# Moving the bf16 transposes of one transformer layer from DMA to TensorE

### What does this kernel compute?

```python
hc = modulate(rmsnorm(ctx, norm_mix[l]), csh_a, csc_a)
hx = modulate(rmsnorm(x, norm_mix[l]), sh_a, sc_a)
qm, km, vm, om, gates, qa, ka, va = project_tokens(hx, w_in[l], qk_conv_w[l], qk_conv_b[l], gate_b[l])
hm, _, _ = mlstm_bidirectional(qm, km, vm, gates_x, st_f, st_b, True)
y_m = mlstm_merge(hm, om, mlstm_norm[l])          # normed heads * gain * sigmoid(o)
y_a = window_attention(apply_rope(qa, cos, sin) * attn_scale, apply_rope(ka, cos, sin), va,
                       ka_c, va_c, attn_sink[l])
x = x + g_a * (jnp.concatenate([y_m, y_a], axis=-1) @ w_out[l])
x = x + g_f * conv_glu(modulate(rmsnorm(x, norm_ffn[l]), sh_f, sc_f),
                       w_up[l], ffn_conv_w[l], ffn_conv_b[l], w_down[l])
return rmsnorm(x, final_norm)
```

### What does the change do?

All four kinds of DMA transpose are gone. In their place TensorE transposes 128x128 blocks with the identity into a PSUM bank as bf16, and a copy brings them to the tile that the DMA wrote before: keys in 5 groups of up to four tiles (krt, copied by ScalarE as kc; eight key buffers in place of two), queries for each of 16 tiles (qrt, qc), attention's results (yt, yc, ScalarE), gated results (ymt, copied by VectorE as ymc). GpSimd issues wqa once six tiles are normed, the first four wq once eight are, and the later quarters of w_ada once twelve are. SyncE's list is left with the loads and stores. All five lists are made anew, over the whole kernel; of the new ones only SyncE's is shown.

```diff
...
+KRG = [[2, 3, 4, 5], [6, 7, 8, 9], [0, 1], [10, 11, 12, 13], [14, 15, 16, 17]]
+KR_OF = {ti: gi for gi, tis in enumerate(KRG) for ti in tis}
...
-    "x": ("x", of("x")), "r": ("rope", range(4)), "l": ("late", [0]), "k": ("kr", of("kvg")), "q": ("qr", of("qa")), "p": ("yat", of("pv")),
-    "1": ("x1", of("n")), "y": ("ym", of("hb")), "F": ("fn", [0]), "Z": ("out", of("fin"))}
+    "x": ("x", of("x")), "r": ("rope", range(4)), "l": ("late", [0]),
+    "1": ("x1", of("n")), "F": ("fn", [0]), "Z": ("out", of("fin"))}
...
 SP_PLAN = (
-    "xxxxrxxkxkrkxxkxrxxqxrqkkxxqxqkkxxqkkqlqkqkqqkqqkqqkkqkqpkppppppppppppppp1yy1y1y1y1y11yy11y1yy1y1y11y1yy1FZZZZZZZZZZZZZZ"
-    "ZZ"
+    "xxxxrxxxrxxxrxxxrxxxxxl1111111111111111FZZZZZZZZZZZZZZZZ"
 )
...
-    krb = [at("krb%d" % i, [128, 128], BF16, blk(2) + 2048 + 256 * i) for i in range(2)]
+    krb = [at("krb%d" % i, [128, 128], BF16, blk(2 if i < 4 else 9) + 2048 + 256 * (i % 4)) for i in range(8)]
...
+    kr_buf = lambda ti: 4 * (KR_OF[ti] % 2) + KRG[KR_OF[ti]].index(ti)
+    kr_no = numbered([ti for ti in NO["kvg"] if ti >= NCT])
...
             elif kind == "slot":
                 T, kblk, _ = SLOTS[i]
                 b = double((kind, i), a_exp, n)
-                w.wait_ge(d_krb[krb_no[kblk] % 2], 16 * (krb_no[kblk] // 2 + 1))
-                w.wait_ge(d_qrb[T % 2], 16 * (T // 2 + 1))
+                w.wait_ge(a_kc, KR_OF[kblk] + 1)
...
+            elif kind == "krt":
+                b = single((kind, i), a_kc, n)
+                for ti in KRG[i]:
+                    if ti < NCT:
+                        w.wait_ge(v_krope, NO["kvg"][ti])
+                    else:
+                        w.wait_ge(g_krope, kr_no[ti])
+                w.wait_ge(v_cst, 1)
+                for s, ti in enumerate(KRG[i]):
+                    ins = e.transpose(psb(b)[:, s * 128:(s + 1) * 128], krb[kr_buf(ti)][:], identb[:])
+                ins.then_inc(p_krt, 1)
+            elif kind == "qrt":
+                b = single((kind, i), a_qc, n)
+                w.wait_ge(g_qrope, n)
+                for s in range(4):
+                    ins = e.transpose(psb(b)[:, s * 128:(s + 1) * 128], qrb[(n - 1) % 2][:, s * 128:(s + 1) * 128], identb[:])
+                ins.then_inc(p_qrt, 1)
+            elif kind == "yt":
+                b = single((kind, i), a_yc, n)
+                w.wait_ge(v_pv, n)
+                for s in range(4):
+                    ins = e.transpose(psb(b)[:, s * 128:(s + 1) * 128], yat[(n - 1) % 2][:, s * 128:(s + 1) * 128], identb[:])
+                ins.then_inc(p_yt, 1)
+            elif kind == "ymt":
+                b = single((kind, i), v_ymc, n)
+                w.wait_ge(a_y, n)
+                for s in range(4):
+                    ins = e.transpose(psb(b)[:, s * 128:(s + 1) * 128], ytm[:, s * 128:(s + 1) * 128], identb[:])
+                ins.then_inc(p_ymt, 1)
...
-                w.wait_ge(d_yat[T % 2], 16 * (T // 2 + 1))
-                w.wait_ge(d_ymT[m % 3], 16 * (m // 3 + 1))
+                w.wait_ge(a_yc, T + 1)
+                w.wait_ge(v_ymc, NO["ymt"][T])
...
+            elif stage == "kc":
+                tis = KRG[i]
+                w.wait_ge(p_krt, i + 1)
+                e.copy(kaT[:, tis[0] * 128:(tis[-1] + 1) * 128], psb(bank_of[("krt", i)])[:, 0:len(tis) * 128]).then_inc(a_kc, 1)
+            elif stage == "qc":
+                w.wait_ge(p_qrt, i + 1)
+                e.copy(ya[i][:].rearrange("p g t -> p (g t)"), psb(bank_of[("qrt", i)])[:, 0:512]).then_inc(a_qc, 1)
+            elif stage == "yc":
+                w.wait_ge(p_yt, i + 1)
+                e.copy(ya[i][:].rearrange("p g t -> p (g t)"), psb(bank_of[("yt", i)])[:, 0:512]).then_inc(a_yc, 1)
...
+            elif stage == "ymc":
+                n = NO["ymt"][i]
+                if n == 2:
+                    w.wait_ge(p_pv, NT)
+                if n > 3:
+                    w.wait_ge(p_out, NO["out"][(i + 3, 1)])
+                w.wait_ge(p_ymt, n)
+                e.tensor_copy(ymT[(n - 1) % 3][:].rearrange("p k t -> p (k t)"), psb(bank_of[("ymt", i)])[:, 0:512]).then_inc(v_ymc, 1)
...
-        for j in range(4, 6):
-            e.dma_start(out=wq[j][:], in_=wqk_d[j]).then_inc(wq_in(j)[0], 16)
-        e.dma_start(out=wqa[:], in_=wqa_d.rearrange("k p n -> p k n")).then_inc(d_wqa, 16)
-        for j in range(6, 8):
+        for j in range(4, 8):
             e.dma_start(out=wq[j][:], in_=wqk_d[j]).then_inc(wq_in(j)[0], 16)
...
+            elif stage == "l_wqa":
+                w.wait_ge(a_xn, 6)
+                e.dma_start(out=wqa[:], in_=wqa_d.rearrange("k p n -> p k n")).then_inc(d_wqa, 16)
             elif stage == "l_wq":
                 w.wait_ge(p_ada, 2)
+                w.wait_ge(a_xn, 8)
                 for j in range(4):
                     e.dma_start(out=wq[j][:], in_=wqk_d[j]).then_inc(wq_in(j)[0], 16)
             elif stage == "l_ada":
                 q, qu = QUARTERS[i]
+                w.wait_ge(a_xn, 12)
                 if i >= 2:
...
-                if m > 2:
-                    w.wait_ge(d_krb[(m - 1) % 2], 16 * ((m - 1) // 2))
+                if KR_OF[i] >= 2:
+                    w.wait_ge(p_krt, KR_OF[i] - 1)
                 w.wait_ge(v_krope, m)
-                e.tensor_tensor(krb[(m - 1) % 2][:], kt1[n % 2][:], kt2[n % 2][:], ALU.add).then_inc(g_krope, 1)
+                e.tensor_tensor(krb[kr_buf(i)][:], kt1[n % 2][:], kt2[n % 2][:], ALU.add).then_inc(g_krope, 1)
...
-            elif stage == "kr":
-                n = NO["kvg"][i]
-                if i < NCT:
-                    w.wait_ge(v_krope, n)
-                else:
-                    w.wait_ge(g_krope, kr_no[i])
-                e.dma_start_transpose(out=kaT[:, i * 128:(i + 1) * 128].unsqueeze(1), in_=krb[(n - 1) % 2][:]).then_inc(d_krb[(n - 1) % 2], 16)
-            elif stage == "qr":
-                n = NO["qa"][i]
-                w.wait_ge(g_qrope, n)
-                e.dma_start_transpose(out=ya[i][:], in_=qrb[(n - 1) % 2][:]).then_inc(d_qrb[(n - 1) % 2], 16)
-            elif stage == "yat":
-                n = NO["pv"][i]
-                w.wait_ge(v_pv, n)
-                e.dma_start_transpose(out=ya[i][:], in_=yat[(n - 1) % 2][:]).then_inc(d_yat[(n - 1) % 2], 16)
...
-            elif stage == "ym":
-                n = NO["hb"][i]
-                if n == 2:
-                    w.wait_ge(p_pv, NT)
-                if n > 3:
-                    w.wait_ge(p_out, NO["out"][(i + 3, 1)])
-                w.wait_ge(a_y, n)
-                e.dma_start_transpose(out=ymT[(n - 1) % 3][:], in_=ytm[:]).then_inc(d_ymT[(n - 1) % 3], 16)
...
```

More of the change, by code:

```diff
@@ L100 @@
 XS = list(range(2, 10)) + [0, 1] + list(range(10, NTT))
+SWEEP = range(NT - 1, -1, -1)
 NO = {k: numbered(v) for k, v in dict(
@@ L114 @@
     pv=range(NT),
+    krt=range(len(KRG)),
+    qrt=range(NT),
+    yt=range(NT),
+    ymt=list(SWEEP),
     kt=range(len(CH)),
@@ L150 @@
                                               r="spr", R="spr2", b="bkt", S="S", f="hf", h="hb", B="bst", O="out", T="tr2", d="down").items()}
-PE_STAGES.update({"u": ("upa", of("up")), "w": ("upv", of("up")), "g": ("gates", [1])})
+PE_STAGES.update({"j": ("krt", of("krt")), "Q": ("qrt", of("qrt")), "Y": ("yt", of("yt")), "m": ("ymt", of("ymt")), "u": ("upa", of("up")), "w": ("upv", of("up")), "g": ("gates", [1])})
 ACT_STAGES = {
+    "K": ("kc", of("krt")), "q": ("qc", of("qrt")), "p": ("yc", of("yt")),
     "x": ("sq", of("x")), "X": ("xn", of("x")), "t": ("mod", of("tr", lambda i: i[1] == 0)), "k": ("va", of("kvg")), "c": ("acc", of("conv")),
@@ L158 @@
 DVE_STAGES = {
+    "M": ("ymc", of("ymt")),
     "a": ("ada", of("ada")), "A": ("adar", of("adar")), "t": ("mod", of("tr", lambda i: i[1] != 0)), "k": ("kr", of("kvg")), "q": ("qr", of("qa")),
@@ L169 @@
     "y": ("og", of("hb")), "H": ("hp", of("hb")), "n": ("np", of("n")), "d": ("wdb", range(NCG)), "z": ("fp", of("fin")), "Z": ("fx", of("fin", by_act)),
-    "A": ("l_ada", of("adar")), "C": ("l_wq", [0]), "v": ("l_wv", [0]), "o": ("l_wo", [0]), "O": ("l_wout", [0, 1]), "u": ("l_up", range(NCG)),
+    "A": ("l_ada", of("adar")), "a": ("l_wqa", [0]), "C": ("l_wq", [0]), "v": ("l_wv", [0]), "o": ("l_wo", [0]), "O": ("l_wout", [0, 1]), "u": ("l_up", range(NCG)),
     "l": ("l_wdn", range(NCG))}
 SP_STAGES = {
-    "x": ("x", of("x")), "r": ("rope", range(4)), "l": ("late", [0]), "k": ("kr", of("kvg")), "q": ("qr", of("qa")), "p": ("yat", of("pv")),
@@ L174 @@
-    "1": ("x1", of("n")), "y": ("ym", of("hb")), "F": ("fn", [0]), "Z": ("out", of("fin"))}
+    "x": ("x", of("x")), "r": ("rope", range(4)), "l": ("late", [0]),
+    "1": ("x1", of("n")), "F": ("fn", [0]), "Z": ("out", of("fin"))}
 PE_PLAN = (
-    "a0t0t1a2k0k1t0t1k0k1c2c0q0t1t2t3t4q0q1k2k0k1q2k3t0t1q2q1k0q2k3q4c1c5c6t1t7t1t7c5c1q7q2q0k1k3s4q1s6t3s4t2s6t3t2s4k3q2q0k1"
-    "q3q1c2k0k3c0k1k3c2c0c1g3p4s6v2s6v0s4s6c1K0K2c3p4s6c0c1s4s6c2v0s4s6c1C4c0C4K2K3p6v2s4c1c0s4s6v2s4c1s6C4A0K2A3C4p6K1c2s4c1"
@@ L181 @@
```

(83 more changed lines are left out.)

### What does the profiler show before the change?

One profiled execution on the slowest core, in us unless ns is written; L12 is line 12 of the kernel. 1 busy time (PEld: TensorE's weight loads), 2 busy tenths in 40 slices (PEclk: granted clock), 3 DMA queues, 4 the chain that ended last, 5 costly groups with the idle time before them and its releaser, 6 DMA issues.

```text
span 941.5 us, 17656 instructions; the slowest of 8 cores (924.9 to 941.5 us)
## 1 busy us (share of the span) xinstructions
PE 822.3 (87%) x5658; PEld 449.1 (48%) x5658; DVE 594.6 (63%) x1180; ACT 469.9 (50%) x826; POOL 365.1 (39%) x450
## 2 busy tenths in 40 slices
PE   0164998989999955887999999999999999999996
PEld 0133545555554434554555554555545554455552
DVE  0032496878766777888866565556655566566676
ACT  0453664777867545898876420333302342223563
POOL 4132384658534547878640070033000150001334
PEclk9997898999999985999999999999999999999998
DMA  9999536469680154333467310162201431000223
GB/s 134 206 201 166 149 81 85 52 75 106 84 99 13 31 104 94 98 82 87 110 117 127 63 27 1 24 112 32 36 1 23 79 56 24 1 1 12 90 113 157
DMA packets 67850, 74.24 MB, mean 79 GB/s; under 512 B 32176, under 2 KB 51632, under 8 KB 67760
## 3 DMA queue, kind: packets, MB, share of 16 engines
q0 software_dynamic: 29696, 37.79, 28.3%
q1 hardware_dynamic: 38064, 35.32, 15.2%
...
## 4 chain that ended last, share of the span: by engine, by line
PE 74%; DMA 10%; DVE 5%; issue 4%; ACT 4%; POOL 2%; SPq 1%; POOLq 0%; DVEq 0%; ACTq 0%
PE pp L538 51%; PE pp L735 16%; DMA xbuf<-x 3%; PE pp L616 2%; PE pp L629 2%; DMA wada<-w_ada 2%; DMA ropet<-rope 1%; DMA xbuf<-ctx 1%; DMA adst<-w_ada 1%; ACT pT L849 1%; DMA kaT<-krb 1%; DVE sTm L1164 1%; PE pp L558 1%; DVE wout L1111 1%; DVE x L1203 1%
## 5 line engine op out<-in xcount | busy, mean ns | idle before, releaser
L538 PE MATMUL pp<-hxT,wub 128*128 128x410 bf16 (+3 forms) x1760 | 318.0, 337 | 3.0 <-ACT hxT L942 1.1
L538 PEld LDWEIGHTS pp<-hxT,wub 128*128 128x128 bf16 x1760 | 169.9, 98 | 144.1 <-issue 12.2
L962 ACT ACTIVATE fac<-pp,ffcw 128x410 f32<-128x410 f32 (+1 forms) x110 | 75.6, 688 | 161.1 <-PE pp L538 159.7
L1230 DVE SCALAR_TENSOR_TENSOR fac<-pp,ffcw,fac 128x410 f32<-128x410 f32 (+2 forms) x110 | 70.7, 643 | 108.3 <-ACT fac L962 108.1
L969 ACT ACTIVATE fac<-fac 128x410 f32<-128x410 f32 (+1 forms) x110 | 59.5, 543 | 111.7 <-DVE fac L1241 111.4
L1261 DVE TENSOR_TENSOR x<-pp,x 128x512 f32<-128x512 f32 x128 | 87.5, 687 | 37.9 <-PE pp L735 37.5
L735 PE MATMUL pp<-wdb,qT 128*128 128x512 bf16 x384 | 103.8, 379 | 0.0
L1374 POOL DMA_DIRECT2D wub<-w_up x22 | 12.3, 563 | 200.4 <-PE pp L538 193.5
L735 PE MATMUL pp<-wdb,kT 128*128 128x512 bf16 x320 | 89.9, 379 | 0.0
L849 ACT ACTIVATE pT<-pp 128x1024 bf16<-128x1024 f32 x78 | 77.2, 1025 | 19.6 <-PE pp L616 19.3
L1241 DVE SCALAR_TENSOR_TENSOR fac<-pp,ffcw,fac 128x410 f32<-128x410 f32 (+1 forms) x110 | 70.0, 637 | 1.4
...
## 6 DMA issues: line engine op xcount, KB each, us to landing
...
```

Source lines behind the costliest of these rows:

```text
L538: ins = e.matmul(ps1(b)[:, c0_:c0_ + n], lhs(k), rhs(k), start=(k == 0), stop=(k == KC - 1))
L962: e.activation(fac[f][:, 0:o1 - o0], ps1(bank_of[("upa", i)])[:, o0 - i0:o1 - i0], AF.Identity, bias=ffcw[:, c, 3:4], scale=ffcw[:, c, 1:2 ...
L1230: e.scalar_tensor_tensor(ac[:, s:m], ps1(bank_of[("upa", i)])[:, o0 - i0 - 1 + s:o1 - i0 - 1], ffcw[:, c, 0:1], ac[:, s:m], ALU.mult, ALU. ...
```

### How long did it take before?

| | before |
|---|---|
| time, median of 3 runs | 939.81 us (939.55 to 940.55) |
| profiled execution's own time | 943.05 us |
| its span on the slowest core (core 3) | 941.5 us |
| spans of the 8 cores | 924.9 to 941.5 us |
| TensorE busy | 822.3 us (87%) |
| VectorE busy | 594.6 us (63%) |
| ScalarE busy | 469.9 us (50%) |
| GpSimd busy | 365.1 us (39%) |
| the chain that ended last | TensorE 74%, DMA 10%, VectorE 5%, issue 4%, ScalarE 4% |

### What was predicted before the run?

It took TensorE as starved for token tiles up to about 100 us, with transfers alone on the chain. Terms -12 - 4 - 5 + 8 + 2 = -11, taken as -13 for the new orders, gave 927 us, 80% between 911 and 942.

### What happened to the run time?

Slower: a run takes 2.6% more time than it did.

The kernel after takes 964.13 us, the median of 4 runs (962.09 to 964.94), beside 939.68 us for the kernel before on the same chip: a ratio of 1.0261, with a 95% interval of 1.0236 to 1.0286. The profiled execution's own time is 963.66 us, its span 962.1 us on core 5 (948.2 to 962.1 over the eight cores).

What follows compares the result with a forecast made beforehand.

Steps and rivals of the forecast that it cites:

- The start: Up to about 100 us, TensorE starves for token tiles; of 18.9 us idle in two stretches, 12 us counted as won.
- 4 from the clock: 4 us more counted as won from TensorE's clock and the stretch behind the two early ones.
- 15 to 25: In the start, the last token tiles should come 15 to 25 us earlier.
- The gated results: First gated result waited 4.58 us for its transpose; TensorE and a copy should take about 1 us; 5 us counted won.
- The transposes on TensorE: 210 new transposes cost 14 us on TensorE; 82 for keys and queries mostly fall into idle time, about 8 us stay.
- 2 us for the copies: 37 copies on ScalarE, estimated 19 us and mostly hidden, and 16 on VectorE; charged 2 us.
- The rival that the prediction named: Middle bound by ScalarE and VectorE, all 53 copies on top of the path: 947 us; chance of slower overall 0.18.
- the 21 us as won: The rival's gain, set against about 28 us of copies on the path.
- 28 us for 53 copies: The rival's cost: all 53 copies on ScalarE and VectorE come on top of the path, about 28 us.
- The new orders: Orders made anew around the earlier data, over the kernel; they move the sum from -11 to -13 us.

### Why was the prediction wrong?

It forecast 927 us, faster, between 911 and 942, and the kernel takes 964.13 us, outside the range. The main cause is that the transposes left a queue where they were hidden and went to engines whose time is on the path there, and the new order added a stretch of attention by itself at half clock. Both were measured: with the kernel's old orders kept and only the transposes moved to TensorE, the time is already 1.84% over that of the kernel before (interval 1.08 to 2.6%; 2.61% for the whole change); and with 174 useless matmuls put into the stretch of attention by itself, the changed kernel takes 954.6 us instead of 964.1 (1.23% over the kernel before instead of 2.61%), at a granted clock of 0.97 instead of 0.69. The two shares are not simply added, since the orders differ.

- **The start: 12 us, and 4 from the clock, forecast as won.** This term failed. TensorE's idle time moved more than it went: TensorE was busier by 7.3 us in the two stretches from 60 to 100 us, and less busy by 4.5 us from 100 to 130 us (first before, then after):

```profile
100.00:130.00 30.00, 28.40 (x186) 15.61 (x183) 21.15 (x52) 23.48 (x40) 16.09 (x24) 1.00 0.49 125
100.00:130.00 30.00, 23.93 (x221) 14.70 (x220) 19.55 (x48) 20.07 (x36) 20.20 (x26) 0.94 0.78 132
```

The last token tile came to ScalarE 6.6 us earlier (116.9 instead of 123.5 us), not 15 to 25, and the last key-value projection ended 1.9 us earlier by the median of the cores, which is less than the cores differ. Four kernels with the old orders up to there and the transposes of keys and queries on TensorE ended it at 145.4, 146.1, 146.4 and 148.6 us, beside 148.6 before and 146.7 with the whole change: moving the transposes won at most some 3 us, and the new order and the weights held back added nothing to it. Transposed keys were on the chain, but what stood behind them, a token load of 14 us in the crowd, still took 14.59 us. The weights held back were issued into the same crowd, those of the queries at 64.7 us, the DMA share from 100 to 130 us rose from 0.49 to 0.78, and the queries' projection started at 82.7 us instead of 65.7 and ended at 149.7 instead of 142.1. The step that failed is to take idle time beside a transfer on the chain as won when that transfer goes.

- **The gated results: 5 us forecast as won.** The sign was wrong. The chain did show 4.58 us for the first, and this wait is now 2.0 us. But in the kernel before TensorE had waited for these transposes 3.1 us in the whole sweep (from the first to the last output projection), 4 times, and about that much was to be had (us in total, times, longest):

```profile
PE pp L538 <- DMA ymT<-ytm: 3.1, 4, 1.5
```

In exchange the sweep grew from 119.8 to 126.1 us; in the old orders from 119.8 to 127.3 us, and putting the gated results alone back on the DMA brought it to 119.4. VectorE had been busy 25.61 of 30 us there, and each tile's copy of 0.415 us is added to it: a second copy of 0.369 us, ahead of the first, lengthened the sweep by 2.7 us for 5.9 us of copies, a second set of transposes on TensorE by nothing. By that share, 0.46, the 16 copies of 0.415 us would make about 3 us of the 6.3, an estimate; which of the new waits between TensorE, ScalarE and VectorE makes the rest is open.

- **The transposes on TensorE: 8 us kept, 2 us for the copies.** About the right size for the middle (from the last key-value projection to the first output projection), and too small in all. In the old orders the transposes of keys, queries and attention's results cost 7.9 us there together, once those of attention's results did not stand where TensorE had to wait for VectorE's division (11.1 us where they did); with the sweep's 8 us it is some 16 us instead of 10. The rival that the prediction named, copies on top of the path, pointed the right way; its 947 us came short, since it still took the 21 us as won and counted nothing for the order. (Its 28 us for 53 copies are 27 by its own rate.)

- **The new orders: 2 us won on top, from -11 to -13.** Failed, and without evidence: nothing had shown that they would be better. TensorE's new list has 75 other stages between its 14th and its 15th score stage, 13 of them steps of the forward states, so no score ran from 200 to 250 us; and 37 of the 78 score stages stand behind the last projection, beside 12 in the old list. From the end of that projection to the last score it took 64.5 us, beside 21.6 before (medians). With all transposes by DMA, the new orders showed the same stretch, at a granted clock of 0.73 and 0.67. In the changed kernel TensorE, busy 33.90 of 50 us in that stretch, fell to a granted clock of 0.69, a pv took 2.36 us instead of 1.22 (the lower of the clock's two levels, 1.2 instead of 2.4 GHz), and the chain of waits runs through these matmuls and the exponentials in turn. The useless matmuls gave back 7.0 us of the 14.5 that the middle had grown; the other 7.5 are near what moving the transposes costs there in the old orders (7.9 to 11.1). That attention spread out again would win back more is not shown: the one order that tried it had waits of its own and took 3.56% more than the kernel before.

The Trainium skill's page "VectorE: DVE Perf Modes", in its sections on the three transpose paths and its rules for kernel authors, gives 390 ns for a transpose of 128x128 on TensorE and 1309 ns by DMA, and advises TensorE where the result may go to PSUM and the DMA otherwise. Here every result had to go on from PSUM to SBUF by a copy, so by that rule the DMA was the path, and the measured time agrees. In this case's traces four blocks by DMA were issued in 1.2 us and landed in 2.5, and a transpose on TensorE took 57 to 68 ns in a row: by length TensorE is ahead. But the longer path cost little where other work covered it (3.1 us of waiting in the sweep), and the shorter one, with a copy out of PSUM, cost some 16 us in the middle and the sweep.
